# The second block's first six projection chunks computed in the first block, ahead of the memory product, in a hybrid decoder layer on eight cores

**Trace summary.** One profiled execution on the slowest core, in us unless ns is written; L12 is line 12 of the kernel. 1 busy time (PEld: TensorE's weight loads), 2 busy tenths in 40 slices (PEclk: granted clock), 3 DMA queues, 4 the chain that ended last, 5 costly groups with the idle time before them and its releaser, 6 DMA issues.

```text
span 375.8 us, 7265 instructions; the slowest of 8 cores (369.5 to 375.8 us)
## 1 busy us (share of the span) xinstructions
PE 319.8 (85%) x2365; PEld 162.8 (43%) x2400; DVE 240.2 (64%) x466; ACT 163.0 (43%) x350; POOL 64.1 (17%) x124
## 2 busy tenths in 40 slices
PE   0497277978998999999997999999979999989992
PEld 0363036434457445445453444445534444444440
DVE  0632274267999673279999732589996621688974
ACT  3554024298232234498252334793242323961331
POOL 3215870001210111001200221003002101001021
PEclk9999859889999999999999999999999999999998
DMA  6999999999959559696500278993001559600014
GB/s 182 281 329 308 260 255 209 166 207 208 143 119 231 166 118 320 142 247 213 135 35 0 105 144 185 221 292 62 0 3 56 183 143 241 222 3 0 2 54 169
DMA packets 26484, 59.75 MB, mean 159 GB/s; under 512 B 3280, under 2 KB 12128, under 8 KB 26432
## 3 DMA queue, kind: packets, MB, share of 16 engines
q1 hardware_dynamic: 19728, 46.07, 41.0%
q0 software_dynamic: 5856, 12.52, 20.6%
q10 hardware_dynamic: 864, 0.69, 0.7%
HBM read 57.38 MB, written 12.34 MB: 186 GB/s over the span
## 4 chain that ended last, share of the span: by engine, by line
PE 46%; DVE 23%; issue 13%; DMA 9%; ACT 3%; POOL 2%; SPq 1%; DVEq 1%; ACTq 1%; POOLq 0%
PE pb L417 23%; PE pb L505 12%; DMA stg<-w_in 7%; PE pb L430 3%; DVE acc L1062 3%; DVE hT L983 2%; DVE sza L1067 2%; DMA ud<-ubuf 2%; DVE p L1023 2%; DVE cb L1050 2%; DVE acc L1058 1%; DVE u L1101 1%; PE pb L517 1%; DVE yy L1095 1%; DVE u L1107 1%
## 5 line engine op out<-in xcount | busy, mean ns | idle before, releaser
L417 PE MATMUL pb<-hT,win 128*128 128x512 bf16 (+1 forms) x788 | 179.3, 381 | 6.6 <-DVE win L989 4.0
L417 PEld LDWEIGHTS pb<-hT,win 128*128 128x128 bf16 x816 | 78.9, 100 | 96.0 <-issue 13.9
L505 PE MATMUL pb<-wout,u 128*128 128x512 bf16 x249 | 56.6, 379 | 6.6 <-DVE u L1071 3.5
L816 ACT ACTIVATE yq<-stg 128x1024 bf16<-128x1024 f32 x17 | 18.0, 1057 | 57.8 <-DVE stg L1124 57.8
L505 PEld LDWEIGHTS pb<-wout,u 128*128 128x128 bf16 x256 | 24.7, 98 | 36.5 <-issue 9.4
L785 ACT ACTIVATE p<-pb,nmx 128x256 bf16<-128x256 f32 x64 | 30.0, 509 | 3.3 <-DVE nmx L1014 3.3
L1014 DVE TENSOR_REDUCE nmx<-pb 128x2 f32<-128x512 f32 x32 | 20.6, 685 | 14.7 <-PE pb L441 14.6
L1124 DVE TENSOR_TENSOR stg<-stg,pb 128x512 f32<-128x512 f32 x34 | 22.9, 684 | 11.2 <-PE pb L505 10.6
L1115 DVE SCALAR_TENSOR_TENSOR stg<-stg,rs,gfin 128x1024 f32<-128x1024 f32 (+1 forms) x18 | 21.9, 1223 | 10.8 <-POOL rs L1347 10.8
L404 PE MATMUL pb<-idb,xh 128*128 128x128 bf16 x136 | 12.1, 240 | 19.2 <-DVE xh L963 19.2
L1344 POOL TENSOR_SCALAR rs<-ss 128x1 f32<-128x1 f32 x17 | 5.0, 296 | 123.6 <-ACT yq L816 123.6
(11 more groups left out here) (147 smaller groups left out, 395.7 us busy)
## 6 DMA issues: line engine op xcount, KB each, us to landing
stg<-xp SPq DMA_DIRECT2D x16, 512.0 KB, 12.9
yp<-stg SPq DMA_DIRECT2D x15, 512.0 KB, 2.8
xpr<-xp SPq DMA_DIRECT2D x14, 512.0 KB, 9.0
stg<-w_in SPq DMA_DIRECT2D x13, 512.0 KB, 13.7
u<-ud SPq DMA_DIRECT2D x27, 135.0 KB, 4.6
win<-w_in POOLq DMA_DIRECT2D x3, 1024.0 KB, 27.8
stg<-w_mem SPq DMA_DIRECT2D x4, 512.0 KB, 11.8
wout<-w_out POOLq DMA_DIRECT2D x1, 2048.0 KB, 49.9
```

The source lines that it names most:

```text
L417: i = pe.matmul(p[:, cols], lhsT=win[:, c, k, :], rhs=hT[b % 2][:, k, cols], start=(k == 0), stop=(k == 7))
L505: i = pe.matmul(banks[t, half][:], lhsT=o[:, k, t * 128:(t + 1) * 128], rhs=wout[:, k, half * 512:(half + 1) * 512], start=(k == 0), stop= ...
L816: act.activation(out=yq[2], in_=x_res((b, t))[0], func=AF.Square, accum_out=ss2[:, n % 4:n % 4 + 1]).then_inc(c_sq2, 1)
```

**Old kernel.**

- time, median of 3 runs: 378.15 us (lowest 377.49)
- profiled execution: 377.41 us
- span of its slowest core: 375.8 us (the cores: 369.5 to 375.8)
- TensorE busy: 319.8 us (85%)
- VectorE busy: 240.2 us (64%)
- ScalarE busy: 163.0 us (43%)
- GpSimd busy: 64.1 us (17%)
- granted TensorE clock, mean: 0.973 of full speed
- chain that ended last: TensorE 46%, VectorE 23%, issue 13%, DMA 9%
- DMA: 59.75 MB, mean 159 GB/s

**Task.**

```python
def mixer_layer(x, ctx_a, ctx_b, mk, mv, g_norm, w_in, ...):
    h = rmsnorm(x, g_norm)
    proj = h @ w_in                                  # 1024 -> 3200 columns
    bg_a, cg_a, v_a, z_a, a_b, g_b, z_b, q_x, z_x = split(proj)
    conv_a, new_ctx_a = causal_dwconv(ctx_a, cg_a * v_a, w_conv_a, b_conv_a)   # 3 taps
    out_a = bg_a * conv_a * jax.nn.silu(z_a)
    u_b = a_b * jax.nn.sigmoid(g_b)
    conv_b, new_ctx_b = causal_dwconv(ctx_b, u_b, w_conv_b, b_conv_b)          # 31 taps
    out_b = jax.nn.silu(layernorm(conv_b, ln_g, ln_b)) * jax.nn.silu(z_b)
    out_x = cross_attn(q, mk, mv) * jax.nn.silu(z_x)     # 4 heads of 64, 256 memory tokens
    return x + concat([out_a, out_b, out_x]) @ w_out, new_ctx_a, new_ctx_b

mk_p, mv_p = mem_kv(mem_prompt, g_mem, w_mk, w_mv)   # prompt: keys and values from rmsnorm(mem)
yp, pa, pb = mixer_layer(x_prompt, 0, 0, mk_p, mv_p, ...)
ys, sa, sb = mixer_layer(x_sample, state_conv_a, state_conv_b, cache_mem_k, cache_mem_v, ...)
# both outputs get a final rmsnorm; keys, values and conv states are outputs too
```

**Change tried.** The tiles of block 1 are normed and transposed in block 0, ahead of the memory tiles, and TensorE computes the gb and ab chunks of block 1 (the inputs of the 31-tap convolution) there, behind the sample's first projections and ahead of the memory product. Block 1 then begins with q. Two more row tiles get buffers of their own (in yq and p). The sample's later projections (zb, cg, v, za, bg) and short convolution move from block 0 to block 1, its 31-tap convolution and norm from block 1 to block 2; its GLU output is kept in om until block 1 copies it into the conv buffer, which lies in hT[0] now. GpSimd does the taps before block 0, the sample's rsqrt between two of its writes of u, and leaves the reading back of u to SyncE's queue, where it stands behind the weights; GpSimd's loads of the last weights stand behind the rsqrts of all tiles up to the memory's. On SyncE's queue the loads of block 1's tiles and of the memory's stand behind the 13 chunks of w_in and ahead of w_mem.

```diff
-PREP = [("p", 0, t) for t in range(4)] + [("s", 0, 0), ("m", 0, 0), ("m", 0, 1)]
-PREP += [("p", b, t) for b in (1, 2, 3) for t in range(4)]
+PREP = [("p", 0, t) for t in range(4)] + [("s", 0, 0)] + [("p", 1, t) for t in range(4)] + [("m", 0, 0), ("m", 0, 1)]
+PREP += [("p", b, t) for b in (2, 3) for t in range(4)]
 NP = {k: i for i, k in enumerate(PREP)}
 
-S = "s"
 OUT = [(b, t) for b in (0, 1, 2) for t in range(4)] + [(S, 0)] + [(3, t) for t in range(4)]
 NO = {k: i for i, k in enumerate(OUT)}
 
-NEXT = [PREP[7:11], PREP[11:15], PREP[15:19], []]
+NEXT = [[], PREP[11:15], PREP[15:19], []]
+
+SB = 1
+
+UW_N = {1: 1, S: 2, 2: 3, 3: 4}
+UI_N = {0: 1, 1: 2, S: 3, 2: 4, 3: 5}
 
 LAST_HALVES = (slice(0, 512), slice(512, 1024))
...
         pT = stg[:].rearrange("p a b -> p (a b)")[:, 4096:6144].bitcast(BF16).rearrange("p (h c) -> p h c", c=512)
         outT = u4[:].rearrange("p a b c -> p (a b c)")[:, 0:4096].rearrange("p (k c) -> p k c", c=512)
-        ubuf_s = hT[1][:].rearrange("p a b -> p (a b)")[:, 0:3 * UW].rearrange("p (j w) -> p j w", w=UW)
+        ubuf_s = hT[0][:].rearrange("p a b -> p (a b)")[:, 0:3 * UW].rearrange("p (j w) -> p j w", w=UW)
+        ub_s = om[:].bitcast(BF16)[:, 0:384].rearrange("p (j w) -> p j w", w=128)
...
 
+        def x_home(n):
+
+            return {2: 2, 3: 3, 7: 3, 8: 4}.get(n, n % 2)
+
         def x_tile(k):
 
             n = NP[k]
-            if n < 4:
-                return x_first[n], d_x[n], 16
-            if n == 6:
-                return x_first[3], d_x[3], 32
-            return xpr[n % 2][:], d_x[n % 2], 16 * (n // 2 - (n > 6 and n % 2 == 0))
+            h = x_home(n)
+            return (x_first + [x_yq])[h], d_x[h], 16 * sum(1 for i in range(n + 1) if x_home(i) == h)
 
         def x_before(n):
 
-            return {4: 0, 5: 1, 6: 3, 7: 5, 8: 4}.get(n, n - 2)
+            same = [i for i in range(n) if x_home(i) == x_home(n)]
+            return same[-1] if same else None
 
         def x_res(k):
 
@@ -276,11 +284,15 @@
 
         def xh_of(n):
 
-            return yq[n - 2] if 2 <= n < 4 else xh[n % 2][:, :]
+            if n in (2, 3):
+                return yq[n - 2]
+            if n in (7, 8):
+                return p_t[:, n - 7, :]
+            return xh[n % 2][:, :]
 
         def xh_before(n):
 
-            return None if n < 4 else n - 4 if n < 6 else n - 2
+            return {4: 0, 5: 1, 6: 4, 9: 5, 10: 6}.get(n, n - 2 if n > 10 else None)
 
         def seqs(ap, w):
             return ap.rearrange("p (s w) -> p s w", w=w)
...
 
         def u_in(e, on, b):
-            n = {0: 1, S: 1, 1: 2, 2: 3, 3: 4}[b]
+
             if b == S:
-                on.wait_ge(*full("out", 0, 3, 1))
+                on.wait_ge(*full("out", SB, 3, 1))
+            elif b == SB + 1:
+                on.wait_ge(*full("s_conv"))
             elif b:
                 on.wait_ge(*full("out", b - 1, 3, 1))
-            if b == 1:
-                on.wait_ge(*full("s_conv"))
-                on.wait_ge(d_uw0[2], 16)
             for j in range(3):
-                on.wait_ge((d_uw0 if b == 0 else d_uw)[j], 16 * n)
+                on.wait_ge(d_uw0[j], 16)
+                if b:
+                    on.wait_ge(d_uw[j], 16 * UW_N[b])
                 for t in range(4):
                     q = slice(32 * t, 32 * t + 32)
                     if b == S:
@@ -389,7 +402,7 @@
                     else:
                         w = 540 - (t == 3)
                         src = ud[128 * j:128 * j + 128, 512 * b + t:512 * b + t + w].rearrange("(g c) w -> c g w", c=32)
-                        e.dma_start(out=u4[q, j, :, 0:w], in_=src).then_inc((d_u4 if b else d_u40)[j], 16)
+                        e.dma_start(out=u4[q, j, :, 0:w], in_=src).then_inc(d_u4[j], 16)
 
 
         def tensor_program(pe):
...
 
-            for t in range(4):
+            for t in range(3):
                 transposes("p", 0, t)
             for b in range(4):
                 g0 = GROUP.get(b)
@@ -601,43 +611,51 @@
                 if b == 0:
 
                     project(b, "gb", 0, slice(0, 256))
+                    transposes("p", 0, 3)
                     project(b, "ab", 0, slice(0, 256))
                     on.wait_ge(d_idf, 16)
                     on.wait_ge(d_cst, 16)
                     project(b, "gb", 0, slice(256, 512))
                     project(b, "ab", 0, slice(256, 512))
-                else:
+                elif b > 1:
                     project(b, "gb", 0)
                     project(b, "ab", 0)
-                project(b, "gb", 1)
-                project(b, "ab", 1)
+                if b != 1:
+                    project(b, "gb", 1)
+                    project(b, "ab", 1)
                 if b - 1 in GROUP:
                     heads_s(GROUP[b - 1] + 1)
-                project(b, "gb", 2)
-                project(b, "ab", 2)
+                if b != 1:
+                    project(b, "gb", 2)
+                    project(b, "ab", 2)
                 if b == 3:
                     out_proj(S, (0,))
                 project(b, "q", 0)
                 project(b, "q", 1)
-                if b == 1:
+                if b == SB + 1:
                     conv_s()
                 project(b, "zx", 0)
-                project(b, "zx", 1)
                 if b == 0:
                     transposes("s", 0, 0)
-                if b == 1:
+                project(b, "zx", 1)
+                if b == SB + 1:
                     ln_stats_s()
                 project(b, "zb", 0)
-                if b == 0:
-                    transposes("m", 0, 0)
                 project(b, "zb", 1)
-                if b == 1:
+                if b == SB + 1:
                     ln_spread_s()
                 project(b, "zb", 2)
                 if b == 0:
-                    transposes("m", 0, 1)
-                    for key, chunks in S_BANKS[:3]:
-                        project_s(key, chunks)
+                    for t in range(3):
+                        project_s(*S_BANKS[t])
+                        transposes("p", 1, t)
+                    transposes("p", 1, 3)
+
+                    for j in range(3):
+                        project(1, "gb", j)
+                        project(1, "ab", j)
+                        if j:
+                            transposes("m", 0, j - 1)
                     memory_kv()
                 if g0 is not None:
                     scores_s(g0)
@@ -683,7 +701,7 @@
                 project(b, "bg", 2)
                 if nxt:
                     transposes(*nxt[3])
-                if b == 0:
+                if b == SB:
                     for key, chunks in S_BANKS[3:]:
                         project_s(key, chunks)
                 out_proj(b, (0, 1))
...
                     out_square(S, 0)
-                if b:
-                    for k in nxt[:2]:
-                        square_x(*k)
+                if b == 0:
+                    square_x("s", 0, 0)
+                for k in nxt[:2]:
+                    square_x(*k)
                 copy_q(b, 0)
                 copy_q(b, 1)
-                if b == 0:
-                    for k in PREP[4:7]:
-                        square_x(*k)
-                if b == 1:
+                if b == SB + 1:
                     conv_out_s()
                 gate_x(b, 0)
                 gate_x(b, 1)
-                for j in range(3):
-                    gate_b(b, j)
-                if b == 1:
+                gate_b(b, 0)
+                gate_b(b, 1)
+                if b == 0:
+                    square_x("p", 1, 0)
+                gate_b(b, 2)
+                if b == SB + 1:
                     ln_silu_s()
                 if b == 0:
-                    front_s()
-                    square_x(*nxt[0])
+                    square_x("p", 1, 1)
+                    tanh_s()
+                    square_x("p", 1, 2)
+                    square_x("p", 1, 3)
+                    q_s()
+                    square_x("m", 0, 0)
+                    tanh(1, 0)
+                    square_x("m", 0, 1)
+                    tanh(1, 1)
+                    tanh(1, 2)
                     memory_out()
-                    square_x(*nxt[1])
                 if g0 is not None:
                     exps_s(g0)
                 for t in range(3):
...
                     out_norm(S, 0)
                 if b == 0:
+                    scale_x("s", 0, 0)
+                    cast_w(9)
+                    copy_h("s", 0, 0)
                     cast_w(10)
-                    scale_x("s", 0, 0)
                     cast_w(11)
+                    cast_w(12)
+                    scale_x("p", 1, 0)
+                    scale_x("p", 1, 1)
+                    copy_h("p", 1, 0)
+                    glu_s()
+                    scale_x("p", 1, 2)
+                    copy_h("p", 1, 1)
+                    scale_x("p", 1, 3)
+                    copy_h("p", 1, 2)
+                    copy_h("p", 1, 3)
```

(118 more changed lines are left out.)

41 lines of the change are left out of this document (18 added, 23 removed).

**Estimate beforehand.** TensorE was taken to bound the kernel (busy 85% of the span). From 378 us, about 13 us won in the first 80 us and about 5 given back for late weights made 370 us; predicted 370.5 us, range 365 to 377.

**Effect.** Change in run time: +1.8%.

The changed kernel takes 385.02 us in the median, where the kernel before takes 378.06 us; the ratio is 1.0177 (95% interval 1.0137 to 1.0218). It is slower, by 1.8%, and the interval lies clear of 1.

What follows compares the result with a forecast made beforehand.

Steps and rivals of the forecast that it cites:

- The idle time in front of the sample's transposes: Block 1's moved chunks and the sample's rsqrt freed from the re-read were to fill TensorE's 7.9 us pause before 49.43 us.
- the sum: Gross gain of about 13 us in the first 80 us, from filled idle TensorE time and lighter VectorE work in block 0.
- 7.9 us of standing still: TensorE idle before the sample's transposes at 49.43 us, as GpSimd's write and re-read of the conv input delayed the sample's rsqrt.
- 1.7 us of fallen clock: Extra cost of the eight matmuls after that pause, which took 3.62 us where eight took 1.89 before it.
- 2.0 us before the memory product: A further TensorE wait in the first 80 us, ahead of the memory product, counted as idle time to fill.
- 1 to 2 us of relief later in block 0: Block 0 loses two scalings and four copies in its VectorE-heavy part, perhaps 1 to 2 us.
- The later start of the last weights: GpSimd's issue moves from 52.71 to about 62 us, landing near 82 us, delaying the conv-gate projection; gives back about 5 us.
- The way in which it could end slower: Memory tiles' chain holds the last weights until 70 us or later, first projection waits until about 90 us; 382 us, chance 0.07.

**Why the prediction was wrong.**

**The main cause.** The change was forecast to win 13 us in the first block, to give 5 of them back there, and to end at 370.5 us. On the slowest core it does win 12.0 us of TensorE's time by the start of block 2, and then loses 20.7 us in blocks 2 and 3. Of these 18.8 us are waits of the 31-tap convolution for its input, and the slow matmuls behind them, because two handovers of that input through HBM come late, both through what the change did to the order of transfers. So the kernel took 385.02 us and not 370.5, a ratio of 1.0177 to the kernel before. With both handovers put right on SyncE's queue, and all else of the change kept, the kernel took 367.2 us, 0.9726 (0.9681 to 0.9771) of the kernel before, and the convolutions' waits for that input were 0.0 us on all eight cores. Neither alone is enough: with only the conv state's store put back the ratio was 0.9988 (0.9946 to 1.0029), with only block 2's y stores moved behind the write 0.9974 (0.9947 to 1.0).

**The idle time in front of the sample's transposes: gone, but the sum came out by luck.** The prediction took 7.9 us of standing still, 1.7 us of fallen clock and 2.0 us before the memory product as fillable, 11.6 us, and 1 to 2 us of relief later in block 0, 13 us in all. TensorE was 12.0 us ahead at block 2's start (200.54 us against 214.91, less 2.4 us of the sample's work put off), on a core where the kernel before was later than on any other; the median of the eight cores was 9.0 us ahead. The parts on the slowest core are not those of the sum:

- 4.2 us were won before the idle time that was to be filled. The first transposes ran at 8.47 us and not at 10.48 (they start anywhere from 8.2 to 10.7 us on the cores of either kernel, so this is not all the change's doing), and waits of 1.59 and 2.37 us for cast weights fell to 0.35.
- 3.2 us were won in the stretch of the 11.6. It took 25.80 us before (39.62 to 65.42) and 34.57 us after (35.82 to 70.39), with 12.0 us more of work in it at full clock. Four waits for the second block's tiles, 3.8 us in all, and 2.7 us of slow matmuls behind them took the place of the old pause, and the wait before the memory product did not go: it is 2.33 us where it was 1.99.
- 1.9 us were won in the memory product, where the first 16 matmuls took 3.61 us and not 5.30, which the sum did not have.
- 2.7 us were won later, where it had 1 to 2.

**The later start of the last weights: did not cost what was reckoned.** The prediction gave back 5 us for it, from an issue at 62 us and a landing at 82 us. The issue came at 60.38 us, the first landing 15.8 us later, at 76.2, and the projection that needs them ran at 80.72 us with no wait. The term should have been 0; with it the forecast would have been 365 us, further from the result but close to the 367.2 us that the kernel takes once neither handover is late.

**The way in which it could end slower: wrong place.** It was sought in the memory tiles' chain in block 0 and priced at 382 us. The time was near by luck, the mechanism was not it: nothing of the net loss lies ahead of 200 us. The outcome, 1.8% slower, falls among those within 2%, which had a chance of 0.45.

**The step that failed** is that the sum stopped at block 0 and carried the net gain unchanged through three blocks whose transfers the diff had reordered. Two lines of it were not costed.

- The store of the prompt's conv state went from the end of SyncE's queue to a place ahead of block 3's stores and writes. It waits for block 3's last GLU, and a queue issues in order, so what was written piece by piece before (from 298.5 us, the re-read from 305.4) all began behind 306.4 us. The re-read started at 317.7 us. The convolutions waited 2.0 and 2.9 us. VectorE waited too, 10.9 us for the sample's residual tile, which stands behind the same store. Put alone into the kernel before, this one move made 386.16 us of 378.44, ratio 1.0175 (1.0122 to 1.0228), about as much as the whole change lost net.
- The sample's 31-tap convolution moved from block 1 to block 2. Its re-read (12 transfers) and the 2 MB of y stores then fell together with GpSimd's load of the third group of keys and values. The write of block 2's input, 0.4 MB, took 16.2 us to land instead of the 8.5 us that it took in block 1 before, the re-read started at 224.3 us though its buffer was free at 216.5, and TensorE waited 3.5 and 4.3 us. With those loads cut to almost nothing and the stores left where they were, the write landed in 10.1 us at most, block 2's waits were gone on the slowest core, and the kernel took 376.08 us. With the stores put behind the write and re-read, and the loads whole, it was 11.9 us, and 375.93 us. The kernel before took 376.72 us beside both. Either is enough, so neither is the cause by itself.

That transfers in GpSimd's queue slow a write in SyncE's is seen in the first of these two runs, where only the loads had changed: 16.3 to 10.1 us at most. The Trainium skill, "DMA: Bandwidth & Descriptors", in "Queues, rings and completion order", says that each DMA engine goes round between the queues that have work for it, a packet at a time; by that rule a second busy queue takes its share from the first, and the trace agrees.

**The clock made each wait cost more than its length.** Around and behind the waits of 3.45 and 4.34 us in block 2 the granted clock was 0.79 of full speed from 226 to 234 us and 0.69 from 234 to 245, 1.00 on either side; those levels are mixtures of 1.2 and 2.4 GHz. The matmuls behind the waits took 4.4 us more than the same ones at full clock, so 7.8 us of waiting cost 12.2. The prediction had used just this on the side of the gain (1.7 us for the eight matmuls behind the old wait), but did not look where the change could bring such a pause about. In the kernel with both handovers put right the same stretch ran at 1.00. The Trainium skill, "TensorE: Matmul & The Clock Gate", "HAM oscillation — how this bites in real kernels", describes a matmul kernel whose waits for a DMA let the clock fall, so that the next tile starts slow. The trace agrees for these two waits; on another core of the changed kernel the 32 matmuls behind a wait of 3.26 us took 1.91 us, full speed.

**What stays open.** Against the changed kernel, the y stores put behind block 2's write and the conv state's store put back bring 2.0% and 1.9% alone and 4.4% together, by the ratios 1.0177, 0.9974, 0.9988 and 0.9726. The intervals do not exclude that they simply add. Nor was it tried how much of block 2's congestion is the sample's re-read itself, since it can't be left out without the convolution that waits for it. One row of the kernel before bears on it: its own block 2 had the keys and values' loads and the last of the y stores in flight but no such re-read, and the three writes landed in 8.3 us in the median. Whether the delay arises in the core's own DMA engines or in the memory that the eight cores share is not told apart by any run. And where the 12.0 us of the front come from was read from the traces alone; no run changed the front.

**What to carry to other kernels.**

When a diff moves work between stages, go through every in-order queue it touches, transfer by transfer, and ask of each one what it waits for and what stands behind it; a 48 KB store that waits for a late result is as costly as the most urgent transfer behind it, here 7.7 us. A gain at the front is a gain only if the handovers through HBM behind it keep their slack, so look up, for each stage that comes earlier or gets new work, which transfers of other queues now fall into the same stretch. And price a wait of TensorE with the slow matmuls that follow it: 7.8 us of waiting cost 12.2 here.

**What the runs showed of the hardware that was not expected.**

- The same three writes of 128 KB each landed in 8.5 us (median) behind 2 MB of stores and twelve re-reads, in 16.2 us with 1 MB of loads through another queue beside them, and in 10.1 us at most once these loads were gone. Here the landing of a small write went with what both queues had in flight, not with its own size.
- Waits of about 3 us did not always cost the clock. In the changed kernel a wait of 3.26 us was followed by 32 matmuls in 1.91 us (core 7), one of 2.90 us by 32 in 3.09 us (core 4), and one of 1.28 us, with waits of 0.62 and 0.98 us close ahead of it, by 32 in 2.87 us (core 2).
- Eight cores doing the same work came apart by 16.1 us (368.3 to 384.4) in the changed kernel, and by 4.9 us (361.5 to 366.4) once the waits were gone. The length of the waits differed by core: in block 2 the convolutions waited 1.2 to 2.8 us in sum on the three cores that ended at 368.3 to 369.4 us, and 6.1 to 8.1 us on the four that ended at 380.5 to 384.4. Why one core's write lands later than another's stays open.
